# A ring of gather slots in a hybrid decoder step: seven and then nine in place of six

## The chip, the cores and the metric

The kernel runs on one core of a Trainium2 chip. The metric is the device time of one launch in microseconds (us). The engines are PE (TensorE, matmuls), VectorE (DVE), ScalarE (ACT), GpSimd (POOL) and SyncE (SP); 16 DMA engines move data between HBM and SBUF. Each engine runs its own instructions in order and waits on semaphores that others raise.

## What is computed

One layer of a decoder, in float32, for 512 prompt tokens and 64 sample tokens: windowed attention and a gated MLP side by side, a cross-attention to 256 memory tokens, and then the product-key expert mixer, in which most of the time goes:

```python
def block(xt):                                   # 128 tokens x 1024
    q = (xt @ w_pq).reshape(128, 8, 2, 128)      # 8 heads, two half keys
    s = jnp.einsum('thcd,hckd->thck', q, sub_keys)
    s1, i1 = lax.top_k(s[:, :, 0], 16)
    s2, i2 = lax.top_k(s[:, :, 1], 16)
    cand = (s1[..., :, None] + s2[..., None, :]).reshape(128, 8, 256)
    cidx = (i1[..., :, None] * 128 + i2[..., None, :]).reshape(128, 8, 256)
    top, sel = lax.top_k(cand, 16)
    idx = jnp.take_along_axis(cidx, sel, axis=-1)
    gate = jax.nn.softmax(top, axis=-1)
    h = jnp.einsum('td,thkd->thk', xt, u_tab[idx])
    a = gelu(h) * gate
    return jnp.einsum('thk,thkd->td', a, v_tab[idx])
```

Every token takes 8 x 16 experts out of 16384, each with a row of 1024 in `u_tab` and one in `v_tab`. A final RMS norm of the residual gives the outputs.

## The kernel before

The code is written out by hand for each engine (`block.sync`, `block.gpsimd`, `block.scalar`, `block.vector`, `block.tensor`), with semaphores between them; no scheduler moves anything. The tokens make five tiles of 128 rows: tile 0 holds the 64 sample tokens twice, tiles 1 to 4 the prompt. The first stage projects, attends, gates and does the cross-attention of tile 0, and ends some 358 us into the span. The expert stage follows.

**The expert stage.** It runs over 36 blocks (`BLOCKS`): four of tile 0 (two heads each, one per copy of the rows) and eight of each prompt tile (one head each). A block has 16 gathers (`TOPK`), so there are 576, counted g = 16 b + k. One gather is an indirect DMA of 128 rows of 2048 numbers, u and v together (1 MB), into a slot (`slots`, `SLOTS` = 6, gather g in slot g % 6). For each gather:

- GpSimd waits until the matmuls of gather g - 6 have read its slot (`v_used`) and issues the DMA (L492). At a block's first gather it also waits for the indices of the block (`idx_ready`).
- VectorE waits for the landing (`landed`) and takes the dot product of the u rows with the normed token rows `xn` (L1145).
- ScalarE takes the gelu (L704), multiplies with the gate (L708) and writes a 128 x 64 diagonal block (L713; six buffers, `DIAGS`).
- PE multiplies the diagonal with the v rows and adds to a PSUM accumulator in 8 matmuls (L1518), and raises `v_used`.

**Beside the gathers** each engine has other steps, at fixed gathers. For block b + 2, PE computes the queries (L1477, in pieces behind gathers 0 to 7), transposes and scores them (L1487, L1498). VectorE takes the top 16 of both key halves (`top_keys`, behind gathers 14 and 15) and, for block b + 1, of the 256 pairs (`best_pairs`, behind 2) and the expert numbers (`experts_of`, behind 4). One top 16 (`top16`) is MAX8, FIND_INDEX8, MATCH_REPLACE8 into a second array, MAX8, FIND_INDEX8 (L1062 to L1066); `chain` marks an instruction for whose end the next one waits. The cross-attention of the prompt tiles runs here too, in eight steps each (`CROSS_AT`): for tile 1 at gathers 1 to 22, for tiles 2 to 4 at 34 to 62, 66 to 94 and 98 to 126. In its first two steps PE computes scores (L1418), VectorE their maximum (L1036) one gather later, ScalarE the exponential (L653) another gather later. The last two add to the residual (`l_add`). At its end comes the norm for the experts (`ffn`, at `FFN_AT`), with a square and a root on ScalarE (L636, L638), the multiply on VectorE, eight transposes on PE (L1400) and two copies on ScalarE: for tile 1 at gathers 25 to 29, for tiles 2, 3 and 4 in blocks 8, 9 and 10. When a tile's blocks are done, VectorE adds the accumulator to the residual (`add_acc`, L1120), and `final` norms it (L720, L721, L1130, L1131) and SP stores it, for tiles 0 to 3 in blocks 12, 14, 21 and 29 and for tile 4 at the end.

**Where things lie.** `A` is 16384 columns of SBUF, `R` 24960, used over and over by stages. `xT` holds the transposed rows of all five tiles (5120 columns, `tile_T`), `xn` the normed rows of all five (5120 columns at the start of `R`). In the late cross-attention the transposed tiles 2 and 3 serve as scratch (`pT_l`, `qcT_l`).

## Time and profile before

| | |
|---|---|
| median of 3 runs | 1866.05 us (1862.79 to 1867.21) |
| the profiled execution | 1859.49 us |
| its span, first to last instruction | 1857.6 us |
| busy: PE, VectorE, ScalarE, GpSimd | 1370.5, 1161.3, 783.1, 659.4 us |
| chain that ended last: DMA, PE, ScalarE, VectorE, issue | 35%, 30%, 13%, 13%, 7% |
| mean granted TensorE clock | 0.857 |

The page cuts the span into 40 slices of 46.4 us and gives for each the DMA engines' busy share and their rate. From the ninth slice on the share stands at 9 tenths or more and the rate between 360 and 421 GB/s. An engine's idle time is put down to what released it. The chain of waits is followed back from the last instruction.

### The profile page before, as it was taken

How to read it: one execution, taken by the hardware profiler on the slowest of the kernel's cores; microseconds unless marked ns; L12 is line 12 of the kernel's file. 1: busy time of each engine (PE TensorE's matmuls, PEld its weight loads, DVE VectorE, ACT ScalarE, POOL GpSimd, SP SyncE). 2: the span in 40 equal slices, each digit the busy share in tenths (PEclk: the TensorE clock that was granted, in tenths of full speed). 3: DMA queues.
4: the chain of work that ended last, by engine and by line, in shares of the span. 5: the costliest groups of instructions: out<-in, count | busy, mean ns of one | idle time of the engine just before them, and what ended most of it. 6: DMA issues, size and time to landing. Idle time of an engine off the chain costs nothing.

```text
span 1857.6 us, 21123 instructions
## 1 busy us (share of the span) xinstructions
PE 1370.5 (74%) x6935; PEld 490.9 (26%) x6935; DVE 1161.3 (63%) x2720; ACT 783.1 (42%) x2298; POOL 659.4 (35%) x583
## 2 busy tenths in 40 slices
PE   5997989888768776676776666767777676776665
PEld 4454555632222221121111111111111111111110
DVE  1223453477676767777766667776666677666764
ACT  2202333255545455553544444444444434444443
POOL 0000000144434344444444444444444444444441
PEclk9998999999898889978788888787888878788866
DMA  9502004599999999999999999999999999999996
GB/s 338 195 1 94 8 1 161 206 401 389 384 419 360 399 408 420 413 421 421 379 421 405 420 421 417 420 402 420 421 419 418 420 412 393 412 421 421 420 419 282
DMA packets 103534, 650.27 MB, mean 350 GB/s; under 512 B 12080, under 2 KB 21040, under 8 KB 28272
## 3 DMA queue, kind: packets, MB, share of 16 engines
q0 software_dynamic: 83056, 604.28, 79.3%
q1 hardware_dynamic: 20368, 44.64, 6.6%
q8 instruction: 55, 0.90, 0.2%
q14 instruction: 55, 0.45, 0.1%
HBM read 645.67 MB, written 4.19 MB: 350 GB/s over the span
## 4 chain that ended last, share of the span: by engine, by line
DMA 35%; PE 30%; ACT 13%; DVE 13%; issue 7%; POOL 1%; SPq 0%; ACTq 0%; DVEq 0%; POOLq 0%
DMA R<-in_peer_uv,R 35%; PE ps L1180 13%; PE ps L1518 10%; DVE R L1145 5%; PE ps L1477 3%; ACT L704 3%; ACT R L713 2%; ACT L684 2%; ACT R L708 2%; ACT R L704 1%; POOL R L492 1%; DVE R L1066 1%; DVE R L1063 1%; DVE R L1065 1%; DVE R L1062 1%
## 5 line engine op out<-in xcount | busy, mean ns | idle before, releaser
L1518 PE MATMUL ps<-R 64*64 64x512 f32 x4608 | 771.9, 749 | 425.1 <-ACT R L713 424.3
L492 POOL DMA_INDIRECT R<-in_peer_uv,R x576 | 657.4, 1141 | 907.6 <-PE ps L1518 780.5
L1145 DVE CUSTOM_DVE_ANT_0 R<-R 128x1024 f32<-128x1024 f32 x576 | 699.9, 1225 | 414.2 <-DMA R<-in_peer_uv,R 403.3
L704 ACT ACTIVATE R<-R 128x1 f32<-128x1 f32 x576 | 116.1, 202 | 669.7 <-DVE R L1145 668.4
L1518 PEld LDWEIGHTS ps<-R 64*64 64x64 f32 x4608 | 137.7, 152 | 807.0 <-ACT R L713 721.1
L1477 PE MATMUL ps<-A,xT 128*128 128x256 f32 x640 | 246.6, 483 | 0.8 <-ACT xT L643 0.8
L713 ACT ACTIVATE R<-R 128x64 f32<-128x64 f32 x576 | 200.3, 348 | 53.8 <-PE ps L1518 0.7
L1477 PEld LDWEIGHTS ps<-A,xT 128*128 128x128 f32 x640 | 113.4, 215 | 284.9 <-issue 281.4
L708 ACT ACTIVATE R<-R 128x1 f32<-128x1 f32 x576 | 169.8, 295 | 21.1 <-ACT R L704 0.4
L1180 PE MATMUL ps<-A,xT 128*128 128x512 f32 (+1 forms) x320 | 120.7, 539 | 1.0 <-ACT R L531 1.0
L482 POOL MEMSET R<- 128x512 f32 x1 | 0.5, 525 | 265.6 <-PE ps L1290 265.6
L1180 PE MATMUL ps<-R,xT 128*128 128x512 f32 x160 | 73.1, 615 | 6.5 <-DVE xT L763 6.5
L1180 PEld LDWEIGHTS ps<-A,xT 128*128 128x128 f32 x320 | 60.6, 190 | 60.3 <-issue 58.3
L704 ACT ACT_TABLE_LOAD x49 | 62.9, 1283 | 0.9
L1145 DVE DVE_READ_ACCUMULATOR2_ANT R<- 128x1 f32 x576 | 47.4, 82 | 0.0
L1062 DVE MAX8 R<-R 128x8 f32<-128x128 f32 (+1 forms) x108 | 36.3, 336 | 13.2 <-ACT R L679 11.9
L1180 PEld LDWEIGHTS ps<-R,xT 128*128 128x128 f32 x160 | 31.0, 197 | 44.9 <-issue 37.3
L684 ACT ACT_TABLE_LOAD x33 | 42.3, 1283 | 0.6
L935 DVE TENSOR_TENSOR x_res<-x_res,ps 128x1024 f32<-128x1024 f32 x6 | 7.3, 1222 | 52.2 <-PE ps L1180 52.2
L1065 DVE MAX8 R<-R 128x8 f32<-128x128 f32 (+1 forms) x108 | 36.7, 340 | 3.7
L1066 DVE FIND_INDEX8 R<-R 128x8 uint32<-128x128 f32 (+1 forms) x108 | 35.6, 329 | 0.0
L1063 DVE FIND_INDEX8 R<-R 128x8 uint32<-128x128 f32 (+1 forms) x108 | 35.6, 329 | 0.0
(210 smaller groups left out, 935.1 us busy)
## 6 DMA issues: line engine op xcount, KB each, us to landing
R<-in_peer_uv,R POOLq DMA_INDIRECT x576, 10.2
A<-in_w_peer_q SPq DMA_DIRECT2D x2, 4096.0 KB, 15.3
A<-in_w_in SPq DMA_DIRECT2D x3, 2048.0 KB, 18.7
R<-in_w_out SPq DMA_DIRECT2D x1, 4096.0 KB, 13.9
xT<-in_xT SPq DMA_DIRECT2D x5, 512.0 KB, 14.3
x_res<-in_x_prompt SPq DMA_DIRECT2D x4, 512.0 KB, 13.4
A<-in_mem_kT SPq DMA_DIRECT2D x1, 2048.0 KB, 9.1
R<-in_cache_mem_v SPq DMA_DIRECT2D x8, 256.0 KB, 4.5
```

The source lines that it names most:

```text
L492: pool.indirect_dma_start(slots[g % SLOTS], None, I["peer_uv"][:, :], bass.IndirectOffsetOnAxis(ap=idx[:, b % 4, k:k + 1], axis=0)).then_i ...
L684: act.activation(gate[:, m, :], bestv, ACT.Exp, bias=negtop, accum_out=esum).then_inc(gexp_ready, 1)
L704: act.activation(hgelu[:, b % 2, col], hdot[:, b % 2, col], ACT.Gelu).then_inc(gelu_ready, 1)
L708: act.activation(coef[:, b % 2, col], gate[:, b % 4, col], ACT.Copy, scale=hgelu[:, b % 2, col])\
L713: act.activation(diag[:, g % DIAGS, :], fold[:, 0:HALF], ACT.Copy, scale=coef[:, b % 2, col])\
L1062: chain(dve.max(vals[:, 0:8], values))
L1063: dve.max_index(inds[:, 0:8], vals[:, 0:8], values)
L1065: chain(dve.max(vals[:, 8:16], rest))
L1145: dve.tensor_tensor_reduce(u_rows[g % SLOTS], u_rows[g % SLOTS], xn[:, t * D:(t + 1) * D], 1.0, 0.0, ALU.mult, ALU.add, hdot[:, b % 2, k:k ...
L1180: ins = pe.matmul(out, lhs(k), rhs(k), start=(k == 0), stop=(k == n - 1))
L1477: ins = pe.matmul(bank(4)[:, j * 256:(j + 1) * 256], tile_T(t)[:, k, :], w_pq[:, k, h * 256:(h + 1) * 256], start=(k == 0), stop=(k == KD ...
L1518: ins = pe.matmul(bank(2 * (t % 2) + q)[rows], diag[tokens, g % DIAGS, :], v_rows[g % SLOTS][tokens, c * 512:(c + 1) * 512], start=first, ...
```

## The change

The ring has seven slots up to gather 139 and nine from gather 140 on (`MORE_FROM`). `slot_of` gives each gather's slot, `held_by` the gather that had it last, and `arrivals` counts the landings in the slot. `R` and `xT` are one tensor now, with the transposed tiles at its end in another order. The room comes from three places: the normed rows `xn` are kept for two tiles at a time in place of five, and so are the transposed rows of the experts (`expert_T`), so that the norms of tiles 3 and 4 move to blocks 15 and 23; the top 16 replaces in the array itself, which takes one more wait (`chain`) for the first FIND_INDEX8; the final norm is written back over the residual, with its scratch in a transposed tile. The final gain has a place of its own and is loaded after the last late residual addition. Of the `fold` table only 64 columns are kept.

```diff
-SLOTS = 6
+SLOTS, MORE_SLOTS = 7, 9
+MORE_FROM = 20 * SLOTS
...
         def tile_T(t):
-            return v3(xT[:, t * D:(t + 1) * D], KD)
+            a = XT + (t + 1) % TILES * D
+            return v3(R[:, a:a + D], KD)
...
-        xn = R[:, 0:5120]
-        slots = [R[:, a:a + ROW] for a in (5120, 7168, 9216, 11264, 15360, 17408)]
+        def xn(t):
+            return R[:, (t % 2) * D:(t % 2 + 1) * D]
+
+        def expert_T(t):
+            return tile_T(t % 2)
+
+        slots = [R[:, a:a + ROW] for a in (5120, 7168, 9216, 11264, 15360, 17408, XT - D, 2048, XT + 3 * D)]
...
+        slot_of = [g % SLOTS if g < MORE_FROM else (SLOTS + g - MORE_FROM) % MORE_SLOTS
+                   for g in range(BLOCKS * TOPK)]
+
         def arrivals(g):
 
-            return 16 * (g // SLOTS + 1)
+            return 16 * slot_of[:g + 1].count(slot_of[g])
+
+        def held_by(g):
+
+            return max((e for e in range(g) if slot_of[e] == slot_of[g]), default=None)
...
-        FFN_AT = {t: [25, 26, 27, 29] if t == 1 else [16 * (t + 6) + i for i in (2, 6, 10, 14)]
-                  for t in range(1, TILES)}
+        FFN_AT = {t: [16 * b + i for i in at] for t, b, at in ((1, 1, (9, 10, 11, 13)), (2, 8, (2, 6, 10, 14)),
+                                                              (3, 15, (2, 6, 10, 14)), (4, 23, (2, 6, 10, 14)))}
...
-            sp.wait_ge(xn_ready, TILES)
+            sp.wait_ge(l_add, 2 * (TILES - 1))
...
-                    if g >= SLOTS:
-                        pool.wait_ge(v_used, g - SLOTS + 1)
+                    if held_by(g) is not None:
+                        pool.wait_ge(v_used, held_by(g) + 1)
                     elif g == 4:
                         pool.wait_ge(qc_done, 5)
+                    elif g == MORE_FROM:
+                        pool.wait_ge(l_add, 2 * (TILES - 1))
...
                 act.wait_ge(acc_added, t + 1)
-                act.wait_ge(u_used, tile_end(t))
-                chain(act.activation(y_out[t], xr(t), ACT.Square, accum_out=stat[:, 64 + t:65 + t]))
+                spare = tile_T(1 if t in (0, 1, 3) else 0)
+                chain(act.activation(spare, v3(xr(t), KD), ACT.Square, accum_out=stat[:, 64 + t:65 + t]))
...
                 chain(dve.max(vals[:, 0:8], values))
-                dve.max_index(inds[:, 0:8], vals[:, 0:8], values)
-                chain(dve.match_replace(rest, vals[:, 0:8], values, LOWEST))
+                chain(dve.max_index(inds[:, 0:8], vals[:, 0:8], values))
+                chain(dve.match_replace(values, vals[:, 0:8], values, LOWEST))
...
-                dve.scalar_tensor_tensor(y_out[t], xr(t), c, g_fin, ALU.mult, ALU.mult).then_inc(fin_y, 1)
+                dve.scalar_tensor_tensor(xr(t), xr(t), c, g_fin, ALU.mult, ALU.mult).then_inc(fin_y, 1)
```

In the program before, GpSimd's queue around gather 140 reads as follows; each row is a gather or a run of like gathers, with the semaphores that it waits on.

```order
L492 DMA R<-in_peer_uv,R 128x2048 [waits v_used,idx_ready]
L492 DMA R<-in_peer_uv,R 128x2048 [waits v_used] x15
L492 DMA R<-in_peer_uv,R 128x2048 [waits v_used,idx_ready]
L492 DMA R<-in_peer_uv,R 128x2048 [waits v_used] x15
L492 DMA R<-in_peer_uv,R 128x2048 [waits v_used,idx_ready]
```

In the changed program the same place, blocks 8 and 9, reads so:

```order
L507 DMA R<-in_peer_uv,R 128x2048 [waits v_used,idx_ready]
L507 DMA R<-in_peer_uv,R 128x2048 [waits v_used] x11
L507 DMA R<-in_peer_uv,R 128x2048 [waits l_add]
L507 DMA R<-in_peer_uv,R 128x2048
L507 DMA R<-in_peer_uv,R 128x2048 [waits v_used] x2
L507 DMA R<-in_peer_uv,R 128x2048 [waits v_used,idx_ready]
```

Gather 140 waits for the late residual additions in place of a slot, and gather 141 for nothing; all others wait as before, for a gather that lies further back.

ScalarE in block 9 of the program before, around the norm of tile 3 (L636, L638) between two diagonals:

```order
L713 ACTIVATE R<-R 128x64
L636 ACTIVATE R,stat<-x_res 128x1024
L638 ACT_TABLE_LOAD
L638 ACTIVATE stat<-stat,eps 128x1
L704 ACT_TABLE_LOAD
L704 ACTIVATE R<-R 128x1
```

ScalarE in block 15 of the changed program, where the same norm (L651, L653) stands now:

```order
L728 ACTIVATE R<-R 128x64
L651 ACTIVATE R,stat<-x_res 128x1024
L653 ACT_TABLE_LOAD
L653 ACTIVATE stat<-stat,eps 128x1
L719 ACT_TABLE_LOAD
L719 ACTIVATE R<-R 128x1
```

The four instructions of the norm, with the table load for the gelu behind them, moved by 96 gathers as they are; tile 4's moved from block 10 to block 23 in the same way.

## Rows read from the trace of the kernel before

**Rows 1.** Groups by line: busy, mean ns | idle before, what ended it.

```profile
L1518 PE MATMUL ps<-R 64*64 64x512 f32 x4608 | 771.9, 749 | 425.1 <-ACT R L713 424.3
L492 POOL DMA_INDIRECT R<-in_peer_uv,R x576 | 657.4, 1141 | 907.6 <-PE ps L1518 780.5
L1145 DVE CUSTOM_DVE_ANT_0 R<-R 128x1024 f32<-128x1024 f32 x576 | 699.9, 1225 | 414.2 <-DMA R<-in_peer_uv,R 403.3
...
L1063 DVE MATCH_VALUE_LOAD R<-R 128x8 f32 x108 | 9.9, 92 | 3.7
```

**Rows 2.** The gathers' DMA queue (packets, MB, share), and their time from issue to landing.

```profile
q0 software_dynamic: 83056, 604.28, 79.3%
...
DMA to landing us min/median/max: 5.4/10.2/13.8
```

**Rows 3.** The chain of waits near the end: start us, length us, what.

```profile
1815.36 10.31 DMA R<-in_peer_uv,R
...
1830.27 10.31 DMA R<-in_peer_uv,R
```

**Rows 4.** Busy us of each engine in stretches, then TensorE clock, DMA share, GB/s.

```profile
10.00:40.00 30.00, 18.88 (x71) 14.91 (x72) 5.71 (x8) 9.39 (x17) 0.00 (x0) 1.00 1.06 367
360.00:402.00 42.00, 34.37 (x207) 17.00 (x205) 26.23 (x62) 25.64 (x67) 19.33 (x18) 1.00 0.99 386
402.00:416.00 14.00, 9.02 (x53) 3.56 (x55) 10.93 (x34) 5.00 (x18) 5.81 (x5) 0.79 1.01 424
416.00:456.00 40.00, 32.88 (x190) 12.36 (x190) 27.86 (x66) 21.69 (x59) 18.95 (x16) 0.93 0.98 383
470.00:490.00 20.00, 17.23 (x93) 5.49 (x85) 9.90 (x19) 10.92 (x32) 8.90 (x8) 0.79 0.87 332
490.00:550.00 60.00, 44.79 (x244) 14.68 (x240) 45.80 (x117) 23.25 (x75) 25.81 (x23) 0.89 1.01 421
550.00:582.00 32.00, 22.35 (x118) 7.23 (x122) 20.21 (x51) 19.17 (x55) 11.66 (x11) 0.84 0.85 327
640.00:670.00 30.00, 22.14 (x121) 7.23 (x122) 17.41 (x44) 15.70 (x50) 12.57 (x12) 0.82 0.94 369
885.00:915.00 30.00, 19.68 (x101) 4.91 (x100) 18.99 (x44) 14.99 (x43) 12.54 (x12) 0.73 0.95 355
1535.00:1555.00 20.00, 11.97 (x78) 3.58 (x78) 13.51 (x27) 10.55 (x31) 9.57 (x9) 1.00 0.91 352
360.00:728.00 368.00, 279.09 (x1533) 99.01 (x1531) 259.87 (x628) 184.54 (x539) 156.93 (x140) 0.89 0.98 396
728.00:1840.00 1112.00, 777.18 (x4082) 202.51 (x4078) 768.17 (x1810) 494.76 (x1531) 498.91 (x436) 0.81 1.01 415
```

**Rows 5.** Timeline of GpSimd, VectorE and ScalarE: start, length, in brackets the idle time before.

```profile
558.59 0.94 POOL L492 DMA_INDIRECT R<-in_peer_uv,R  x1 [4.59 <-PE ps L1518]
561.49 0.69 DVE L1036 TENSOR_REDUCE stat<-ps 128x2 f32<-128x512 f32 x1 [4.45 <-PE ps L1418]
563.61 0.20 ACT L704 ACTIVATE R<-R 128x1 f32<-128x1 f32 x1 [5.38 <-DVE R L1145]
563.67 1.85 POOL L492 DMA_INDIRECT R<-in_peer_uv,R  x1 [4.15 <-PE ps L1518]
...
727.00 1.83 POOL L492 DMA_INDIRECT R<-in_peer_uv,R  x1 [0.37 <-PE ps L1518]
...
1830.27 0.94 POOL L492 DMA_INDIRECT R<-in_peer_uv,R  x1 [1.55 <-PE ps L1518]
```

**Rows 6.** The chain of waits at the norm of tile 1 on ScalarE.

```profile
435.85 1.04 ACT R L636 x2
...
438.51 1.28 ACT L704
```

**Rows 7.** VectorE's timeline within one top 16.

```profile
490.68 0.28 DVE L1063 FIND_INDEX8 R<-R 128x8 uint32<-128x128 f32 x1
490.88 0.07 DVE L1064 MATCH_VALUE_LOAD R<-R 128x8 f32 x1
```

More of the change, by code:

```diff
@@ L107, in hybrid_step @@
         x_res = sb("x_res", TILES * D)
-        xT = sb("xT", KD * NTOK)
         A = sb("A", 16384)
-        R = sb("R", 24960)
+        R = sb("R", 24960 + KD * NTOK)
         ident = sb("ident", P)
@@ new lines, in hybrid_step @@
+        g_fin = R[:, 4096:5120]
+        fold = R[:, 20480:20544]
+        diag = v3(R[:, 20544:20928], DIAGS)
+        parts = v3(R[:, 20928:20960].bitcast(U32), 2)
+        chosen = v3(R[:, 20960:20992], 2)
+        hdot = v3(R[:, 20992:21024], 2)
+        hgelu = v3(R[:, 21024:21056], 2)
+        coef = v3(R[:, 21056:21088], 2)
+        negtop = R[:, 21088:21089]
+        esum = R[:, 21089:21090]
+        rsum = R[:, 21090:21091]
+        ss = v3(R[:, 21632:21888], 2)
+        cand = R[:, 21888:22144]
@@ L228, in hybrid_step @@
+        onehot = R[:, 22144:22656]
+        q_sb = R[:, 22656:23168]
+        qT_sb = v3(R[:, 23168:23680], 4)
+        idx = v3(R[:, 23680:23744].bitcast(U32), 4)
+        gate = v3(R[:, 23744:23808], 4)
+        topv = v3(R[:, 23808:23840], 2)
+        topi = v3(R[:, 23840:23872].bitcast(U32), 2)
+        bestv = R[:, 23872:23888]
+        besti = R[:, 23888:23904].bitcast(U32)
         ssq = [stat[:, 0:2], stat[:, 2:4]]
@@ L290, in hybrid_step @@
         best_ready, gexp_ready, idx_ready = sem("best_ready"), sem("gexp_ready"), sem("idx_ready")
-        landed = [sem(f"landed{i}") for i in range(SLOTS)]
+        landed = [sem(f"landed{i}") for i in range(MORE_SLOTS)]
         gate_ready = sem("gate_ready")
@@ L487, in _ @@
                     g = b * TOPK + k
-                    if g >= SLOTS:
-                        pool.wait_ge(v_used, g - SLOTS + 1)
+                    if held_by(g) is not None:
+                        pool.wait_ge(v_used, held_by(g) + 1)
                     elif g == 4:
                         pool.wait_ge(qc_done, 5)
+                    elif g == MORE_FROM:
+                        pool.wait_ge(l_add, 2 * (TILES - 1))
                     pool.indirect_dma_start(
-                        slots[g % SLOTS], None, I["peer_uv"][:, :],
-                        bass.IndirectOffsetOnAxis(ap=idx[:, b % 4, k:k + 1], axis=0)).then_inc(landed[g % SLOTS], 16)
+                        slots[slot_of[g]], None, I["peer_uv"][:, :],
+                        bass.IndirectOffsetOnAxis(ap=idx[:, b % 4, k:k + 1], axis=0)).then_inc(landed[slot_of[g]], 16)
         @block.scalar
@@ L1099, in experts_of @@
                     last = (s - 4) * TOPK + TOPK - 1
-                    dve.wait_ge(landed[last % SLOTS], arrivals(last))
+                    dve.wait_ge(landed[slot_of[last]], arrivals(last))
                 dve.scalar_tensor_tensor(idx[:, m, :], chosen[:, 0, :], float(NKEYS), chosen[:, 1, :],
@@ L1141, in _ @@
                     g = b * TOPK + k
-                    dve.wait_ge(landed[g % SLOTS], arrivals(g))
+                    dve.wait_ge(landed[slot_of[g]], arrivals(g))
                     if g >= 2 * TOPK:
                         dve.wait_ge(gelu_ready, g - 2 * TOPK + 1)
-                    dve.tensor_tensor_reduce(u_rows[g % SLOTS], u_rows[g % SLOTS], xn[:, t * D:(t + 1) * D], 1.0, 0.0,
-                                             ALU.mult, ALU.add, hdot[:, b % 2, k:k + 1]).then_inc(u_used, 1)
+                    u = u_rows[slot_of[g]]
+                    dve.tensor_tensor_reduce(u, u, xn(t), 1.0, 0.0, ALU.mult, ALU.add, hdot[:, b % 2, k:k + 1]).then_inc(u_used, 1)
                     if b + 1 < BLOCKS:
@@ L1476, in q_mm @@
                 for j, h, k in steps[first:end]:
-                    ins = pe.matmul(bank(4)[:, j * 256:(j + 1) * 256], tile_T(t)[:, k, :],
+                    ins = pe.matmul(bank(4)[:, j * 256:(j + 1) * 256], expert_T(t)[:, k, :],
                                     w_pq[:, k, h * 256:(h + 1) * 256], start=(k == 0), stop=(k == KD - 1))
@@ L1518, in expert @@
                     ins = pe.matmul(bank(2 * (t % 2) + q)[rows], diag[tokens, g % DIAGS, :],
-                                    v_rows[g % SLOTS][tokens, c * 512:(c + 1) * 512], start=first, stop=last)
+                                    v_rows[slot_of[g]][tokens, c * 512:(c + 1) * 512], start=first, stop=last)
                 ins.then_inc(v_used, 1)
```

52 lines of the change are left out of this document (15 added, 37 removed).

## The prediction

> **What bounds the kernel now.** I read the page first: which engine waits for which, in the three costly groups. [rows 1] GpSimd, which issues the 576 gathers, sits idle 780.5 us for the PE line that frees a slot (L1518); VectorE sits idle 403.3 us until a gather has landed; PE sits idle 424.3 us for ScalarE. All wait in a ring, so none of these sums is a saving. What tells more is the rate. The gather queue moved 604.28 MB [rows 2], and the stage runs from 360 us to the last landing at 1830.27 + 10.31 = 1840.6 us [rows 3]. At the rate of an undisturbed stretch, 421 GB/s over 490 to 550 us with the DMA share at 1.01 [rows 4], those bytes need 604.28 / 0.421 = 1435 us, or 2.49 us a gather. So this stage of 1480 us is bound by DMA, and what can still be gained is the time in which it ran below 421.
>
> The last rounds show the ring when nothing disturbs it [rows 3]: a slot is issued at 1815.36 and the slot's next issue comes at 1830.27, 14.91 us later, which is 6 x 2.49. Of that 10.31 us go from issue to landing, and 4.6 us to the dot product, the gate, the diagonal and the matmul that frees the slot. The shortest landing of the run took 5.4 us [rows 2], so in the steady ring a gather spends 10.31 - 5.4 = 4.9 us queued behind others. That is the slack: work on the consuming engines may hold slots up to 4.9 us longer before the DMA queue runs dry.
>
> Some stretches use it up. I cut the stage at each dip of the page's rate row, and took for each stretch its length x (1 - GB/s / 421) [rows 4]. Before gather 140 (issued at 727.0 us [rows 5]) there are five: 3.5 us at 360 to 402, 3.6 at 416 to 456, 4.2 at 470 to 490, 7.1 at 550 to 582, 3.7 at 640 to 670: 22.1 us, against 368 x (1 - 396/421) = 21.9 by the one row of the whole stretch. After it, 1112 x (1 - 415/421) = 15.8 us, of which the largest cluster, 885 to 915, is 4.7 and the next, 1535 to 1555, 3.3. Together 37.7 us.
>
> What a dip is made of can be seen at 550 to 567 us [rows 5]. VectorE waits 4.45 us for the two score matmuls of the late cross-attention (L1418, before its maximum in L1036), ScalarE's gelu then waits 5.38 us for the dot behind it, and GpSimd waits 4.59 and 4.15 us for slots where the steady wait, at 1830 us, is 1.55.
>
> **The change, part by part.** *Seven slots up to gather 139.* Each slot adds one gather, 2.49 us, to the ring: slack 7.4 instead of 4.9. A dip gets back at most that once, and all of it if it is smaller. All five are larger, so 5 x 2.49 = 12.5 us. It counts in full only if the consumers catch up between dips; from 490 to 550 the DMA was full again while VectorE was busy 45.8 of 60 us and PE 44.8 [rows 4], a spare quarter, so they do. *Nine slots from gather 140.* Slack 4.9 + 3 x 2.49 = 12.4 us, 7.5 more; every dip behind it is below 7.5, so all 15.8 us come back. Sum so far: 28.3 us.
>
> *Waits on GpSimd's queue.* Gather 140 waits for all eight late residual additions; the last comes right behind VectorE's dot 127, and gather 139, ahead of it on the queue, already waits for PE to have done gather 132, so it costs nothing. Gather 6 loses its wait for a slot; its price is inside the first dip. The indices of the next block are ready behind the dot of its predecessor's fifth gather, twelve gathers ahead of need; nine slots stay below that.
>
> *FFN norms of tiles 3 and 4 moved* from blocks 9 and 10 to 15 and 23, since only two normed tiles are held. The same instructions, elsewhere: on ScalarE a square of 1.04 us, a table load with the root, and the table load back, from 435.85 to 438.51 + 1.28 = 439.8 [rows 6]. That 4 us was at the edge of the old slack and is far inside 12.4, so zero; without the cover it is what exceeds the slack, not more than 4 us each. VectorE's multiply and PE's eight transposes go along, and all are needed only from queries of blocks 18 and 26 on.
>
> *Top-16 in place.* The replace now waits until the index search has finished. In the trace the search's second piece runs 490.68 to 490.96 and the replace's first starts at 490.88 [rows 7], so 0.08 us of overlap go; the chained neighbour, 3.7 us idle over 108 [rows 1], adds 0.03. So 108 x 0.11 = 12 us on VectorE, 0.3 a block of 40 us; hidden by its idle time. *The rest:* final norm written back over the residual, its scratch in the transposed tiles, the final gain loaded earlier on SP's queue (with only output stores behind it, which wait for the results themselves), half a constant table. The operations and sizes are the same; zero. The tail from last landing to end, 1857.6 - 1840.6 = 17.0 us, stays.
>
> *The steady rate* I leave at 421. The rows know 424 (402 to 416 us) and, in the first loads, 367 with the share at 1.06 [rows 4]; at 424 the bytes need 1425 us, 10 less, at 367 far more, and the stretch nearest in kind is the gathers' own 421. The Trainium skill, page "DMA: Bandwidth & Descriptors", section "Bandwidth", gives 341 GB/s for 1 MB moved from HBM on this kind of queue and 425 for 16 MB. By it, with more in flight counting like a larger transfer, an estimate is 13 us less than the sum. The trace agrees with the upper figure already at six slots, so nothing is left for depth to add.
>
> **The sum.** The profiled execution took 1859.49 us, 1.9 over its span, and the median of the three runs is 1866.05, 6.6 above it. 28.3 us less: 1831 for a profiled execution, **1838** for the median.
>
> **Rivals.** *More comes back.* A dip before gather 140 consists of two or three waits, and if VectorE and PE regain a slot between them the extra gather counts twice. At most everything lost: 37.7 us, 1828. For it: GpSimd's waits at 558.59 and 563.67 are apart by two gathers' time [rows 5]. Against: no full stretch lies between them. A rate of 424 would come out at the same place.
>
> *Half comes back, since the loss is not all starvation.* In the dips the DMA share falls less than the rate: 0.99, 0.98, 0.87, 0.85 and 0.94 [rows 4]. If only the idle share is curable, the five hold 0.4, 0.8, 2.6, 4.8 and 1.8 us; with at most 2.49 each that is 8.0, and 10.4 / 22.1 of the later 15.8 is 7.4: 15 us, 1851. Against it: those windows lie right behind slot waits, where few packets are queued.
>
> *Landings lengthen with more in flight.* Each us by which the unqueued part of a landing, 5.4 us now, grows is a us less of slack. From 2.5 us on, the early 12.5 are gone while the later dips (at most 4.7, against 7.5 - 2.5 = 5.0) still fit: 15.8 us back, 1850. For it, landings reach 13.8 us; against, that is queueing, as the ring's own sum shows [rows 2, 3]. The Trainium skill, same page, section "Latency and other measured facts", says that HBM access latency goes from 0.2 us to 2 us at high load. By that rule 1.8 us of slack go, the early gain is 5 x 0.7 = 3.5 and the sum 19 us, 1847; no run here shows it, and the share of 1.01 says that the load is high already.
>
> *It doesn't do what it says:* another wait takes the slot's place on GpSimd's queue (the indices, or gather 140's). Gain zero, 1866. Against it: the index lead of twelve gathers and the place of gather 139, above; for it only that the profile names the last of several waits, so one that is met today leaves no trace.
>
> *Slower: the rate falls with depth.* With 7 to 9 gathers queued in place of 6, DMA packets to one SBUF could get in each other's way. 1% of rate is 14.3 us on 1435; it decides at 2%, where it eats the 28.3, and at 3% (408 GB/s) the gathers need 604.28 / 0.408 = 1481 us, 46 more, less 28.3: 1884. For it, the 367 GB/s of the first loads; against, landings up to 13.8 us [rows 2], 13.8 / 2.49 or five gathers in flight, in stretches that average 421.
>
> **How the numbers follow.** Forecast 1838: 0.62. More: 0.12. Half: 0.10. Longer landings: 0.04. Nothing: 0.06. Rate falls: 0.06. Range 1825 to 1855: it takes in the first four, from 1828 to 1851 with the runs' own spread of some 4 us, and leaves 0.12 out. 0.3% is 5.6 us, about what a measurement of this kernel can tell; so faster 0.88, same 0.06, slower 0.06.
>
> **What would show it.** The rate row at 419 to 421 in every slice after 728 us, including where the dips were; dips before it smaller by 2.5 us each, the one at 550 still to be seen at about 4.6. Median issue to landing in a steady stretch is 7 x 2.49 - 4.6 = 12.8 us before gather 140 and 17.8 behind it. GpSimd's steady wait stays near 1.5 us. The moved FFN steps at blocks 15 and 23 leave no mark on the rate. VectorE's idle time for landings shrinks, and its busy time per 40 us rises by the shorter stage. Wrong would be: a full share at clearly less than 421 behind gather 140; GpSimd waiting for VectorE's indices; or landings that do not lengthen, which would say that another wait holds the issue back.

## The result, and the profile after the change

| | before | after |
| --- | --- | --- |
| median, us | 1866.63 (1862.79 to 1867.45, 4 runs) | 1852.14 (1848.75 to 1854.5, 4 runs) |
| profiled execution, us | 1859.49, span 1857.6 | 1848.75, span 1846.9 |
| ratio after / before | | 0.9925, 95% interval 0.9904 to 0.9946 |

The change gains 14.5 us where 28.3 were forecast: the sign is right, the time lies inside the range, and the size is half. It is the time of the rival *Half* (1851), so the question is whether that rival's reason holds, and where the other half went.

**Groups and queues**, answering [rows 1, 2] (same columns; L507 was L492, L1161 was L1145, L1533 was L1518). GpSimd's idle time for a freed slot and VectorE's for a landing shrink a little; the bytes are the same. The last two rows, the queues that bring instructions to the engines, are new here and will matter: 0.90 MB in 55 loads are 16.4 KB each, 0.45 MB in 55 are 8.2 KB.

```profile
L1533 PE MATMUL ps<-R 64*64 64x512 f32 x4608 | 772.1, 749 | 413.7 <-ACT R L728 407.8
L507 POOL DMA_INDIRECT R<-in_peer_uv,R x576 | 645.2, 1120 | 899.1 <-PE ps L1533 768.6
L1161 DVE CUSTOM_DVE_ANT_0 R<-R 128x1024 f32<-128x1024 f32 x576 | 699.3, 1225 | 377.2 <-DMA R<-in_peer_uv,R 363.3
...
q0 software_dynamic: 83056, 604.28, 79.2%
...
q8 instruction: 55, 0.90, 0.2%
q14 instruction: 55, 0.45, 0.1%
```

**The chain near the end**, answering [rows 3]. A landing takes 17.73 us where it took 10.31, and a slot comes round in 1809.63 - 1787.29 = 22.34 us, nine times 2.48. The prediction had 17.8 and 9 x 2.49: the ring is as deep as the change says, and its pace is unchanged.

```profile
1787.29 17.74 DMA R<-in_peer_uv,R
...
1809.63 17.73 DMA R<-in_peer_uv,R
```

**Windows**, answering [rows 4] (busy us of each engine, then TensorE clock, DMA share, GB/s), and the last ones new. Behind 728 us the rate is 419 where it was 415; the dip at 885 is gone (355 before, 421 now), those at 1535 and 550 are smaller (352 and 327, now 397 and 364). And there is a new thing at the end: from 1820 us on the rate falls to 213, 28 and 11 GB/s.

```profile
360.00:402.00 42.00, 36.01 (x187) 18.82 (x188) 26.92 (x69) 22.96 (x59) 17.71 (x16) 0.88 0.92 355
...
416.00:456.00 40.00, 33.28 (x184) 12.82 (x180) 29.97 (x70) 21.59 (x59) 17.87 (x16) 0.91 1.01 419
470.00:490.00 20.00, 17.19 (x96) 6.09 (x96) 11.88 (x29) 12.14 (x38) 10.69 (x8) 0.83 0.98 379
...
550.00:582.00 32.00, 24.24 (x128) 7.52 (x131) 20.90 (x49) 18.51 (x57) 14.31 (x13) 0.82 0.92 364
640.00:670.00 30.00, 24.99 (x147) 8.75 (x146) 21.83 (x55) 14.74 (x46) 14.63 (x13) 0.86 0.96 383
885.00:915.00 30.00, 18.67 (x114) 4.92 (x110) 21.38 (x55) 13.96 (x42) 13.72 (x13) 0.88 1.01 421
1535.00:1555.00 20.00, 13.31 (x78) 2.99 (x75) 12.81 (x33) 7.69 (x27) 9.47 (x10) 0.78 1.00 397
360.00:728.00 368.00, 288.41 (x1578) 104.23 (x1578) 266.62 (x641) 187.33 (x551) 167.10 (x147) 0.88 0.99 403
728.00:1820.00 1092.00, 761.62 (x4026) 198.27 (x4030) 768.55 (x1797) 488.93 (x1511) 478.12 (x430) 0.82 1.01 419
1815.00:1820.00 5.00, 3.99 (x20) 0.63 (x20) 2.49 (x5) 1.69 (x6) 0.28 (x1) 0.50 1.02 424
1820.00:1825.00 5.00, 3.99 (x20) 0.63 (x20) 2.53 (x5) 1.69 (x6) 0.00 (x0) 0.50 0.51 213
1825.00:1830.00 5.00, 2.98 (x20) 0.56 (x20) 2.53 (x5) 1.69 (x6) 0.00 (x0) 0.84 0.07 28
1830.00:1835.00 5.00, 4.05 (x20) 0.61 (x16) 2.32 (x4) 1.69 (x6) 0.00 (x0) 0.50 0.03 11
```

In the kernel before, the same stretch of its end keeps its rate until the last landing:

```profile
1835.00:1840.00 5.00, 2.85 (x16) 0.51 (x16) 2.47 (x4) 1.69 (x6) 0.00 (x0) 0.81 1.02 423
1840.00:1845.00 5.00, 3.97 (x16) 0.61 (x16) 2.47 (x4) 1.75 (x7) 0.00 (x0) 0.53 0.18 75
```

**GpSimd**, answering [rows 5]: the two waits in the dip behind 550 us are as long as before (4.59 and 4.15 there), and the steady wait near the end is 1.54 where it was 1.55.

```profile
555.94 0.93 POOL L507 DMA_INDIRECT R<-in_peer_uv,R  x1 [4.87 <-PE ps L1533]
561.01 1.84 POOL L507 DMA_INDIRECT R<-in_peer_uv,R  x1 [4.13 <-PE ps L1533]
```

```profile
1809.63 0.94 POOL L507 DMA_INDIRECT R<-in_peer_uv,R  x1 [1.54 <-PE ps L1533]
```

**The moved FFN norms**, answering [rows 6]: the square of tile 3 now starts at 992.09 us and that of tile 4 at 1316.1, and the rate around them is full.

```profile
970.00:1000.00 30.00, 22.15 (x111) 5.78 (x112) 22.86 (x58) 16.56 (x48) 12.19 (x11) 0.72 1.01 422
...
1310.00:1345.00 35.00, 25.11 (x138) 7.60 (x138) 24.14 (x50) 19.89 (x55) 15.36 (x14) 0.85 1.01 421
```

**What the end says.** While the rate falls, VectorE still does a dot every 2.5 us (its 2.53 busy us in each 5 are two dots), and each waits for a landing. At 28 GB/s a whole gather of 1.05 MB would take 37 us. So nearly all of those gathers was there already, and what was still to come, at a share of 0.07 (1/16 is 0.06) and 28 GB/s (421/16 is 26), is the traffic of about one DMA engine of sixteen. A gather lands when its last piece has come. **The rate and the share are means over sixteen engines; the pace of the landings is that of the slowest.**

The trace names no DMA engine, but it keeps the times at which the semaphore of a slot is raised, sixteen times for each gather. In after, behind gather 380, the last of the sixteen comes 4.4 to 7.8 us behind the fifteenth (median 6.2, over the 173 gathers there that have all sixteen recorded); in before it is at most 2.2 us (median 0.4). Gathers land 2.5 us apart and no delay behind gather 140 is much over 1 us, so a lag of over 4 us cannot pass from one sixteenth to another between two gathers: the same sixteenth is late all along. That this sixteenth is one DMA engine's share is inferred.

**A ledger of landings.** A dot that waited for DMA starts as its gather lands. In steady stretches such dots are 2.485 us apart; whatever two of them are further apart is a landing delay. Summed over VectorE's timeline this gives, in us, each row from the one profiled execution of its kernel (the kernels e1 to h2 come below):

| kernel | first dot starts | delays up to gather 140 | delays behind it | last dot starts |
| --- | --- | --- | --- | --- |
| before | 363.9 | 24.9 | 25.3 | 1843.0 |
| before, profiled again | 365.7 | 27.6 | 26.1 | 1848.3 |
| after | 366.6 | 16.4 | 20.5 | 1832.3 |
| e1, more code on VectorE | 368.8 | 25.8 | 39.9 | 1863.3 |
| e2, more code on ScalarE | 368.7 | 18.8 | 25.2 | 1841.5 |
| e3, more code on PE | 368.7 | 18.7 | 19.8 | 1836.1 |
| e4, less code on VectorE | 366.9 | 18.7 | 18.3 | 1832.8 |
| e5, six slots (twice) | 368.9, 369.1 | 33.4, 31.3 | 24.4, 25.0 | 1855.5, 1854.3 |
| e6, seven slots | 366.1 | 16.6 | 23.1 | 1834.6 |
| e7, stores late | 367.2 | 17.3 | 16.4 | 1829.7 |
| e8, score steps later | 368.8 | 14.8 | 19.8 | 1832.2 |
| f1, e4 + e7 + e8 | 368.5 | 14.2 | 13.8 | 1825.4 |
| e9, six slots, old top 16 | 365.4 | 27.9 | 24.9 | 1847.1 |
| h1, after, old top 16 | 365.5 | 17.7 | 20.2 | 1832.3 |
| h2, f1 with old top 16 | 365.6 | 14.5 | 12.5 | 1821.4 |

Between the two profiles: 8.5 us back early, 4.9 late (from unrounded starts), 2.7 lost ahead of the first gather, 10.7 in all, which is the difference of the spans, 1857.6 - 1846.9. The other profile of before lies nearer to its median, and against it the change gains 11.3 early and 5.6 late and loses 1.0 at the start, 16.0 of span. The measured 14.5 lies between.

**What the late delays are made of.** VectorE's timeline of after (start, length, in brackets the idle time before) has a typical one:

```profile
838.50 1.23 DVE L1161 CUSTOM_DVE_ANT_0 R<-R 128x1024 f32<-128x1024 f32 x1 [0.77 <-DMA R<-in_peer_uv,R]
841.97 1.22 DVE L1161 CUSTOM_DVE_ANT_0 R<-R 128x1024 f32<-128x1024 f32 x1 [1.89 <-DMA R<-in_peer_uv,R]
844.45 1.23 DVE L1161 CUSTOM_DVE_ANT_0 R<-R 128x1024 f32<-128x1024 f32 x1 [1.25 <-DMA R<-in_peer_uv,R]
846.95 1.23 DVE L1161 CUSTOM_DVE_ANT_0 R<-R 128x1024 f32<-128x1024 f32 x1 [1.26 <-DMA R<-in_peer_uv,R]
```

The first gap is 3.47 us, the next are 2.48 and 2.50: the 0.98 is never made up. The rate shows nothing of it (459 GB/s from 838 to 839 us, 410 and 401 in the next two). What does fall there is one instruction load; the DMA queues from 838 to 840 us:

```profile
q0 software_dynamic: 118, 0.86, 103.1%
q14 instruction: 1, 0.01, 1.1%
```

Behind gather 140 there are 17 such marks of 0.8 to 1.0 us, some 24 gathers apart, each beside a load of queue q14: 16.4 us. Four more, together 4.2 us, stand where a finished tile's output is stored. That is the whole 20.5. If this reading is right, the added slots have nothing left to give behind gather 140.

The single packets of the kept trace show where such a mark comes from. A packet of a gather is 8.2 KB as well and takes 0.31 us (median behind gather 140). The load at 839.87 us takes 0.34, and a gather's packet that starts within 0.02 us of its end takes 0.97 in place of 0.31: 0.34 + 0.97 - 0.31 = 1.00, where the mark is 0.98. All seventeen loads have such a packet, of 0.96 or 0.97 us, right behind them. Behind most of the other loads of q14, which leave no mark here, that packet takes 0.65 to 0.69.

### The profile page after: what moved, and what is told of

Same layout as the page of the kernel before. It is cut to its first block, busy times and chain, and to the rows that moved or that the text cites. A ratio compares the mean times of both kernels' runs of the same rounds, so it can differ in the third digit from the quotient of the medians.

```text
span 1846.9 us, 21118 instructions
## 1 busy us (share of the span) xinstructions
PE 1371.2 (74%) x6935; PEld 493.1 (27%) x6935; DVE 1171.7 (63%) x2720; ACT 782.6 (42%) x2298; POOL 647.3 (35%) x583
## 4 chain that ended last, share of the span: by engine, by line
DMA 44%; PE 27%; DVE 12%; ACT 10%; issue 6%; POOL 1%; SPq 0%; ACTq 0%; DVEq 0%; POOLq 0%
DMA R<-in_peer_uv,R 44%; PE ps L1195 13%; PE ps L1533 8%; DVE R L1161 5%; PE ps L1492 2%; ACT L719 2%; ACT R L728 2%; ACT R L723 1%; ACT L699 1%; ACT R L719 1%; DVE R L1078 1%; DVE R L1081 1%; DVE R L1079 1%; DVE R L1080 1%; DVE R L1077 1%
## 5 line engine op out<-in xcount | busy, mean ns | idle before, releaser
L1533 PE MATMUL ps<-R 64*64 64x512 f32 x4608 | 772.1, 749 | 413.7 <-ACT R L728 407.8
L507 POOL DMA_INDIRECT R<-in_peer_uv,R x576 | 645.2, 1120 | 899.1 <-PE ps L1533 768.6
L1161 DVE CUSTOM_DVE_ANT_0 R<-R 128x1024 f32<-128x1024 f32 x576 | 699.3, 1225 | 377.2 <-DMA R<-in_peer_uv,R 363.3
L1533 PEld LDWEIGHTS ps<-R 64*64 64x64 f32 x4608 | 137.7, 152 | 794.7 <-ACT R L728 693.9
L1492 PE MATMUL ps<-A,R 128*128 128x256 f32 x640 | 244.4, 480 | 0.8 <-ACT R L658 0.8
L1492 PEld LDWEIGHTS ps<-A,R 128*128 128x128 f32 x640 | 112.8, 214 | 284.5 <-issue 280.8
L1195 PE MATMUL ps<-R 128*128 128x512 f32 (+3 forms) x328 | 109.3, 493 | 29.0 <-DVE R L805 20.3
L1195 PE MATMUL ps<-A,R 128*128 128x512 f32 (+1 forms) x320 | 120.7, 539 | 1.0 <-ACT R L546 1.0
L1195 PEld LDWEIGHTS ps<-R 128*128 128x128 f32 x328 | 58.7, 196 | 75.2 <-issue 60.5
L1195 PEld LDWEIGHTS ps<-A,R 128*128 128x128 f32 x320 | 60.6, 190 | 60.3 <-issue 58.3
L1161 DVE DVE_READ_ACCUMULATOR2_ANT R<- 128x1 f32 x576 | 47.2, 82 | 0.0
L1077 DVE MAX8 R<-R 128x8 f32<-128x128 f32 (+1 forms) x108 | 36.3, 336 | 16.4 <-ACT R L694 14.9
## 6 DMA issues: line engine op xcount, KB each, us to landing
A<-in_w_peer_q SPq DMA_DIRECT2D x2, 4096.0 KB, 14.6
x_res<-in_x_prompt SPq DMA_DIRECT2D x4, 512.0 KB, 13.3
```

The lines of the kernel that those rows point to most:

```text
L507: pool.indirect_dma_start(slots[slot_of[g]], None, I["peer_uv"][:, :], bass.IndirectOffsetOnAxis(ap=idx[:, b % 4, k:k + 1], axis=0)).then_ ...
L1077: chain(dve.max(vals[:, 0:8], values))
L1161: dve.tensor_tensor_reduce(u, u, xn(t), 1.0, 0.0, ALU.mult, ALU.add, hdot[:, b % 2, k:k + 1]).then_inc(u_used, 1)
L1195: ins = pe.matmul(out, lhs(k), rhs(k), start=(k == 0), stop=(k == n - 1))
L1492: ins = pe.matmul(bank(4)[:, j * 256:(j + 1) * 256], expert_T(t)[:, k, :], w_pq[:, k, h * 256:(h + 1) * 256], start=(k == 0), stop=(k == K ...
L1533: ins = pe.matmul(bank(2 * (t % 2) + q)[rows], diag[tokens, g % DIAGS, :], v_rows[slot_of[g]][tokens, c * 512:(c + 1) * 512], start=first, ...
```

## The experiments

Theory **S** (straggler): landings are paced by the slowest DMA engine; VectorE's instruction loads and the output stores delay it, each by its own price, and slots only cure the starvation. Rival **D** (depth, mean rate): the lost time is starvation of the whole queue, and more code on an engine is free while its idle time covers it. All ratios are to the kernel before, timed beside it on the same chip. The median of the kernel before was 1861.7 to 1866.6 us beside the different runs, so a difference of two medians from different runs can be off by some us, and the ratios decide.

### More code on one engine at a time

Ten (nine) waits on a semaphore that is long satisfied, ahead of each dot, each gelu or each expert matmul of the changed kernel; e4 takes VectorE's wait for the gelu away, whose purpose other waits serve already.

```
 e1   for _ in range(10):
          dve.wait_ge(xn_ready, 1)      # ahead of each dot
 e2   for _ in range(9):
          act.wait_ge(xn_ready, 1)      # ahead of each gelu
 e3   for _ in range(9):
          pe.wait_ge(xn_ready, 1)       # ahead of each expert matmul
 e4  -if g >= 2 * TOPK:
     -    dve.wait_ge(gelu_ready, g - 2 * TOPK + 1)
```

e1. 

> The changed kernel with ten already satisfied waits on VectorE ahead of each dot product, which the build packs into 5 more instructions a gather, 2880 in all (184 KB of instructions, 22.5 loads of 8 KB). Theory S: landings are paced by one of the 16 DMA engines, which also brings VectorE's instructions; each of its loads delays the landings by 0.96 us, as in the trace of the changed kernel. Expected: 22.5 x 0.96 = 21.6 us slower than the changed kernel, about 1874, with landing gaps of 3.4 us twice as often. Theory D: what was not gained was lost to consumers that hold slots; the added waits hide in VectorE's idle time of some 12 us a block, expected 0 to 3 us slower, 1852 to 1855.

e2. 

> The changed kernel with nine satisfied waits on ScalarE ahead of each gelu, again 2880 more instructions and as many bytes. Theory S: ScalarE's loads left no mark on the landing gaps in the trace, so 0 to 2 us, 1852 to 1854. Theory S2, that every engine's instruction loads delay the landings: about as much as the same instructions on VectorE, some 20 us, 1872. Theory D: 0 to 3 us.

e3. 

> The changed kernel with nine satisfied waits on PE ahead of each expert's matmuls, 2880 more instructions (11 loads of 16 KB). Theory S: 0 to 2 us, 1852 to 1854, since PE's loads left no mark on the landing gaps. Theory S2: 11 loads of twice the size, 10 to 20 us. Theory D: PE's round trip gets longer by five instructions, 0 to 3 us.

e4. 

> The changed kernel without VectorE's wait for the gelu of 32 gathers before (implied by the landing, which follows that gelu), 544 of 3066 instructions, 484 left out by the build. Theory S: 484 / 128 = 3.8 loads fewer, 3.8 x 0.96 = 3.6 us faster, about 1848.5. Theory D: 0 to 1 us.

Measured: e1 1874.75 us, 1.0052 (1.003 to 1.0074), slower than before the change; e2 1859.17, 0.9969 (0.9956 to 0.9982); e3 1853.1, 0.994 (0.9921 to 0.9958); e4 1848.58, 0.9911 (0.9884 to 0.9939). The instruction queues' rows, of e1, e2, e3 (q8) and e4 in turn, against 55 and 55 in the changed kernel:

```profile
q14 instruction: 78, 0.64, 0.1%
```

```profile
q14 instruction: 78, 0.64, 0.1%
```

```profile
q8 instruction: 66, 1.08, 0.2%
```

```profile
q14 instruction: 52, 0.43, 0.1%
```

e1 has 23 loads more and takes 22.6 us more, 0.98 a load (23.7 by the ratios). e4 has three fewer and takes 3.6 us less, where three marks are 2.9; but its interval overlaps that of the changed kernel (0.9904 to 0.9946), so its time alone shows no gain; its late delays fall by 2.2. In e1 the marks stand every 12 gathers, as here from 1391.61 to 1395.07, 3.46 us and then 2.48:

```profile
1391.61 1.23 DVE L1163 CUSTOM_DVE_ANT_0 R<-R 128x1024 f32<-128x1024 f32 x1 [0.50 <-DMA R<-in_peer_uv,R]
1395.07 1.23 DVE L1163 CUSTOM_DVE_ANT_0 R<-R 128x1024 f32<-128x1024 f32 x1 [2.23 <-DMA R<-in_peer_uv,R]
1397.55 1.23 DVE L1163 CUSTOM_DVE_ANT_0 R<-R 128x1024 f32<-128x1024 f32 x1 [1.25 <-DMA R<-in_peer_uv,R]
```

That VectorE stands still for its code is no explanation: a VectorE that merely started one dot late would make it up at the next, whose gather would lie ready. D falls. e3's eleven PE loads cost nothing that can be told, as S said. The 33 PE loads behind gather 140 in after take 0.9 to 1.1 us each, 35.0 in all, more than all late delays together (20.5), so they cannot all stand in the sixteenth that is late. **e2 missed**: S expected 0 to 2 us, and it cost 7.0 us for 23 loads (8.2 by the ratios). Its marks are 0.66 us every 13.3 gathers, 0.050 us a gather, against VectorE's 0.96 every 24, 0.040. 0.66 is about what the packets say: a load of 0.31 and 0.69 in place of 0.31 for the packet behind it. So S holds in a wider form: ScalarE's loads also delay landings, but stay hidden as long as another engine is further behind; doubled, they overtake it. That they ride on another DMA engine than VectorE's is inferred from this, not seen.

The Trainium skill, page "Runtime: NRT & Kernel Launch", section "Instruction fetch mechanics", says of an engine's code that crossing a block boundary is "mostly hidden". For PE these runs agree; for VectorE, in the changed kernel, each load costs 0.96 us of the kernel's time, and the measurement decides.

### Depth by itself

```
 e5  SLOTS, MORE_SLOTS = 6, 6
     MORE_FROM = 96 * SLOTS
 e6  SLOTS, MORE_SLOTS = 7, 7
```

e5. 

> The changed kernel with six slots for all gathers, all else of the change kept. Theory S: of the gain, 8.5 us before gather 140 and 4.9 behind it came from the slots, as the landings of the two traces show, so both go: 1852 + 13.4 = 1865.5, the time before, and the rest of the change (top 16 in place, moved norms, final norm in place) costs nothing. Rival R: the rest costs something that the slots paid for (the first gather starts 2.6 us later in the changed trace): 1868 or more.

e6. 

> The changed kernel with seven slots for all gathers. Theory S: behind gather 140 the landings of the changed kernel are late only by VectorE's instruction loads and by the stores, which no slot removes; what six slots lost there beyond that, 4.9 us, came from holds at most 2.5 us over their slack, so seven slots do nearly what nine do: 0 to 1 us slower than nine, 1852 to 1853. Rival P, that each slot behind gather 140 gives its share: two thirds of 4.9 lost, 1855.4, with landing gaps that six slots had at gathers 204 to 209 and 238 to 241 still there.

Measured: e5 1867.88 us, 1.0017 (1.0001 to 1.0032); e6 1851.84, 0.9938 (0.9916 to 0.996). Seven slots throughout give all that can be told from the whole change; the two slots more behind gather 140 add 0.0013, 2.4 us, within the intervals (2.6 us by the ledger, 23.1 against 20.5). And the rest of the change is not free with six slots: slower than before, and 4 to 8 us more of early delays than in the two profiles of before.

### Stores and score steps

e7 holds the output stores, on SP's queue, until the last gather has landed. e8 puts the score steps of the second to fourth late tile one gather later on VectorE and ScalarE, so that VectorE does not wait for PE as at 561 us [rows 5].

```
 e7  +sp.wait_ge(landed[slot_of[BLOCKS * TOPK - 1]], arrivals(BLOCKS * TOPK - 1))
 e8  ScalarE: -lambda i: 2 if i < 2 else 1
              +lambda i, t: (2 if t == 1 else 3) if i < 2 else 1
     VectorE: -lambda i: 1
              +lambda i, t: 2 if i < 2 and t > 1 else 1
```

e7. 

> The changed kernel with all output stores held back until the last gather has landed. Theory S: in a stage paced by one DMA engine at its full rate, each byte of other traffic on it adds its time: the four early stores move 1.84 MB, 4.4 us at 421 GB/s, and disappear under the tail of 15 us: 1852.1 - 4.4 = 1847.7. Theory D, slots held by consumers set the pace: stores are hidden, 0.

e8. 

> The changed kernel with the two score steps of the late cross-attention further apart for tiles 2 to 4: VectorE takes the maximum two gathers behind PE's scores in place of one, ScalarE the exponential three in place of two. Theory S: before gather 140 the landings are late by 16.4 us, of which 6 are VectorE's loads and the rest round trips of these steps (gathers 46 to 49, 66 to 84, 110 to 119). With the wait of VectorE for PE gone, 3 to 5 us come back: 1847 to 1849. Rival: the round trip waits somewhere else, on PE or ScalarE, 0 to 1 us.

Measured: e7 1845.07 us, 0.9899 (0.9875 to 0.9922); e8 1846.19, 0.9896 (0.9872 to 0.9919). Both intervals overlap that of the changed kernel (0.9904 to 0.9946), and by the ratios the gains are 4.9 and 5.4 us, where the medians say 7.1 and 5.9. What carries e7 is the ledger: the late delays fall from 20.5 to 16.4, just the 4.1 of the stores. The store of tile 1 is issued at 976.48 us in after; the dots that waited for DMA around it, first in after and then in e7, are five gathers apart, 13.62 and 12.42 = 5 x 2.48 us:

```profile
973.82 1.22 DVE L1161 CUSTOM_DVE_ANT_0 R<-R 128x1024 f32<-128x1024 f32 x1 [1.26 <-DMA R<-in_peer_uv,R]
...
987.44 1.23 DVE L1161 CUSTOM_DVE_ANT_0 R<-R 128x1024 f32<-128x1024 f32 x1 [1.16 <-DMA R<-in_peer_uv,R]
```

```profile
974.69 1.23 DVE L1162 CUSTOM_DVE_ANT_0 R<-R 128x1024 f32<-128x1024 f32 x1 [1.25 <-DMA R<-in_peer_uv,R]
...
987.11 1.23 DVE L1162 CUSTOM_DVE_ANT_0 R<-R 128x1024 f32<-128x1024 f32 x1 [0.19 <-DMA R<-in_peer_uv,R]
```

A store of 0.5 MB at 421 GB/s would be 1.25 us for all engines, so this cost is plain traffic, moved to the end where the queue is empty. Of e8's 5.4 us the ledger shows 1.6 early and 0.7 late; the rest is not explained and may be noise.

### Three edits together, and the kernel before once more

f1 is e4, e7 and e8 in one kernel; the other run is the kernel before, unchanged.

f1. 

> The changed kernel with three edits together: VectorE's wait on the gelu's semaphore ahead of each dot left out (484 instructions fewer), the output stores held until the last gather has landed, and the score steps of the second to fourth late tile one gather later on VectorE and ScalarE. Theory S (landings are paced by the slowest DMA engine, and what delays them are VectorE's code loads, output stores and slots that come late): the three gains stand in different places and add up, 3.6 + 7.0 + 5.9 = 16.5 us off 1852.1, so 1836 (1833 to 1839). Rival D (the stage is bound by the mean rate, 421 GB/s, which slices behind 728 us already show at nine slots): nothing left to gain there but the early dips, at most 5.9, so 1846 or more.

Before, again. 

> The kernel before, profiled once more. Its first gather lands at 363.9 us in the profile that stands ahead of the prediction, the changed kernel's at 366.6, with TensorE at half clock around 174 to 184 us. If the change causes that (theory C), this profile shows full clock there and a first landing within 0.6 us of 363.9; if it differs from one execution to the next (theory V), the first landing may come 2 to 4 us later here too, between 366 and 369.

Measured: f1 1841.3 us, 0.9874 (0.9853 to 0.9895): below D's 1846 in all six executions, clear of the changed kernel's interval, and short of the 1836 that S expected. The late part came as expected, 20.5 to 13.8, which is the stores' 4.2 and three loads fewer of 0.96. Early it gave 2.2 and not 5.9, and its first dot is 1.9 later. The 16.5 us that S added up were differences of medians, each known to some 4 us, and it took their errors along.

The kernel before took 1864.95 us, and its first gather landed at 365.65, not 363.9. The windows from 173 to 185 us of before as in [rows 4], of this second profile of it, and of after differ in TensorE's granted clock: 0.93, which is 2.4 GHz for nearly all of it, then 0.56 and 0.52, which is 1.2 GHz for nearly all of it. In all three TensorE had been busy for 25.80 to 25.82 of the 33 us before.

```profile
173.00:185.00 12.00, 8.67 (x85) 7.07 (x84) 5.35 (x9) 5.04 (x11) 0.00 (x0) 0.93 0.47 160
```

```profile
173.00:185.00 12.00, 9.78 (x61) 7.17 (x62) 3.60 (x6) 2.65 (x5) 0.00 (x0) 0.56 0.43 146
```

```profile
173.00:185.00 12.00, 10.05 (x59) 7.24 (x59) 3.17 (x4) 2.35 (x4) 0.00 (x0) 0.52 0.41 142
```

So most of the 2.7 us is a difference between executions, which the kernel before has as well; 0.4 to 1.0 remains for the change.

### The top 16 in place

e9 is e5 with the old top 16 (replaced values in a tile of their own); h1 is the changed kernel, and h2 f1, with the replaced values in the first columns of the tile that the expert selection writes afterwards.

```
 +rest = onehot[:, 0:values.shape[1]]          # e9: tiles of their own
  chain(dve.max(vals[:, 0:8], values))
 -chain(dve.max_index(inds[:, 0:8], vals[:, 0:8], values))
 -chain(dve.match_replace(values, vals[:, 0:8], values, LOWEST))
 -chain(dve.max(vals[:, 8:16], values))
 -return dve.max_index(inds[:, 8:16], vals[:, 8:16], values)
 +dve.max_index(inds[:, 0:8], vals[:, 0:8], values)
 +chain(dve.match_replace(rest, vals[:, 0:8], values, LOWEST))
 +chain(dve.max(vals[:, 8:16], rest))
 +return dve.max_index(inds[:, 8:16], vals[:, 8:16], rest)
```

e9. 

> The changed kernel with six slots throughout, and besides with the top 16 as before the change: the replaced values go to a tile of their own, so the replace does not wait for the index search. With six slots alone (in-place top 16) it took 1867.88 us, 1.0017 of the kernel before. Theory T (the in-place top 16 is what the rest of the change costs, with no slack behind six slots): 0.41 us ahead of the first gather and some 2 to 3 us in the early dips come back, so 0.9995 to 1.0005 of the kernel before, about 1865, with early delays in the landings of 25 to 28 us as before. Rival N (the top 16 hides behind VectorE's idle time, as predicted): only the 0.4 us, ratio 1.0015, early delays of about 33 us as with six slots alone.

e5 again. 

> The changed kernel with six slots throughout, once more, beside the run with the old top 16 on the same chip, for the comparison of the two: 1.0017 of the kernel before by the first look (1.0001 to 1.0032), with the first landing at 368.9 us. If the first stage differs from one execution to the next (theory V), its profile may show the first landing near 366 us instead.

h1. 

> The changed kernel, seven and nine slots as they are, with the replaced values of each top 16 in the first columns of the tile that the expert selection uses afterwards, so that the replace does not wait for the index search. Theory H (the added slots hide the longer top 16; only its 0.4 us ahead of the first gather show): 1851.7 us, 0.9923 of the kernel before, early delays about 16 us as in the changed kernel. Rival E (it lengthens the early dips with seven slots too, as with six): 3 to 4 us back, 1848 to 1849, 0.9905 to 0.991, early delays of 12 to 13 us.

h2. 

> The three edits together (fewer VectorE instructions, stores behind the last landing, score steps one gather later), which took 1841.3 us, 0.9874 of the kernel before, and the old top 16 besides. Theory H: 0.4 us, 0.987, 1841. Rival E: 3 to 4 us, 0.9855, 1838.

Measured: e9 1863.99 us, 0.9999 (0.9988 to 1.001), and e5 beside it 1868.63, 1.0014 (1.0002 to 1.0026); h1 1847.59, 0.9929 (0.9915 to 0.9942), h2 1837.27, 0.9866 (0.985 to 0.9881). With six slots the in-place top 16 is what the rest of the change costs: without it the kernel is the one before, in time and in early delays (27.9). The two intervals overlap a little, and part of the 4.6 us between the medians (twelve executions each, on one chip) is the later first dot, whose cause is open; what speaks for the top 16 are the early delays, 3.4 and 5.5 us less without it. With seven and nine slots it costs nothing that can be told (0.9929 against 0.9925, early delays 17.7 against 16.4). The longer chain is the predicted one; the rows of after that answer [rows 7] show the replace's first piece 0.03 us behind the end of the search (488.10 + 0.29), where it started 0.08 ahead of it. From its first MAX8 to its last FIND_INDEX8 a top 16 of 128 values takes 1.81 us in after and 1.67 in h1, 0.14 more, where the prediction had 0.11:

```profile
488.10 0.29 DVE L1078 FIND_INDEX8 R<-R 128x8 uint32<-128x128 f32 x1
488.42 0.09 DVE L1079 MATCH_VALUE_LOAD R<-R 128x8 f32 x1
488.50 0.28 DVE L1079 MATCH_REPLACE8 R<-R 128x128 f32<-128x128 f32 x1
```

H holds in both (h2 against f1: 0.9866 and 0.9874). h2 is the fastest version measured, 24.4 us below the kernel before beside it (1861.68), where the changed kernel is 14.5 below; the two intervals do not meet.

## Why the prediction was half right

**The early step was right, a little too large.** Five dips, 2.49 us each, 12.5 us: the ledger gives 8.5 or 11.3, by the profile of before that one takes. Dip by dip, with the prediction's own measure: the one at 550 loses 32 x (1 - 364/421) = 4.3 us, and 4.6 was to be left of it; at 470 to 490, 2.0 (1.7 was to be left); at 416 to 456, 0.2 (1.1); at 640 to 670, 2.7 (1.2). The first, 360 to 402, loses 6.6, more than the 3.5 before, since that window begins with the later first landing. Over the whole stretch that measure leaves 368 x (1 - 403/421) = 15.7 of 21.9, so 6.2 came back. e9 against h1, both with the old top 16, shows the slots without the rest: 27.9 down to 17.7, 10.2. With the top 16 in place, e5 against e6, it is 33.4 or 31.3 down to 16.6, more than the 12.5, as the seventh slot then also hides the longer top 16.

**The late step failed: "every dip behind it is below 7.5, so all 15.8 us come back".** In the rate they nearly did: 1092 x (1 - 419/421) = 5.2 us are lost behind 728 where it was 15.8. But the landings gained 4.9 only. The step turned the mean rate of sixteen DMA engines into a pace of landings. Its 15.8 were the engines' mean idle time; what set the time were 25.3 us of landing delays in before and 20.5 in after. Of the 20.5, 16.4 are VectorE's instruction loads and 4.2 output stores, on which a slot has no hold. In before the marks beside VectorE's loads come to some 9 us only: several loads leave none, and those show with more slots. The dots beside the load at gather 472, and that load in the DMA queues (from 1581 to 1582 us), in before:

```profile
1580.91 1.23 DVE L1145 CUSTOM_DVE_ANT_0 R<-R 128x1024 f32<-128x1024 f32 x1 [1.03 <-DMA R<-in_peer_uv,R]
1583.38 1.23 DVE L1145 CUSTOM_DVE_ANT_0 R<-R 128x1024 f32<-128x1024 f32 x1 [0.89 <-DMA R<-in_peer_uv,R]
...
q14 instruction: 1, 0.01, 2.1%
```

and in after (the load from 1569 to 1570 us):

```profile
1569.01 1.23 DVE L1161 CUSTOM_DVE_ANT_0 R<-R 128x1024 f32<-128x1024 f32 x1 [0.79 <-DMA R<-in_peer_uv,R]
1572.39 1.23 DVE L1161 CUSTOM_DVE_ANT_0 R<-R 128x1024 f32<-128x1024 f32 x1 [1.80 <-DMA R<-in_peer_uv,R]
...
q14 instruction: 1, 0.01, 2.0%
```

The step is 2.47 us in before and 3.38 in after, for the same gather. So the slots took some 12 us of starvation (25.3 less 9 for the loads and 4.2 for the stores, if the stores cost there what they do in after), and some 7 of it went to loads that starvation had covered; 4.9 were left. With seven slots throughout (e6) the late delays are 23.1, so the seventh slot gives about half of the 4.9. The rate that came back was the other engines running ahead, as far as the ring lets them: the bytes moved ahead of landed gathers are mostly 0.5 to 1.4 MB in before and grow from 0.8 MB at gather 139 to 3 to 4 MB behind gather 380 in after. They pay it back at the end, from 1820 us on: 5 x (1 - 213/424) + 5 x (1 - 28/424) + 2.3 x (1 - 11/424) = 9.4 us below full rate until the last landing, against 3.0 x (1 - 75/424) = 2.5 in before.

**"The rest: zero" was right here and not in general.** The in-place top 16 is hidden by the seventh slot, and with six it costs 0.0015 to 0.0018, 3 us. The prediction priced it at 0.3 us a block against VectorE's idle time on average; with six slots the cost stands in the early delays (31.3 and 33.4 against 27.9), so the average did not cover it there. Which wait passes it on is not shown. The moved FFN norms leave no mark, as predicted. The tail is unchanged, 14.6 us from the start of the last dot to the end in both; the prediction took 17.0 from the last landing in the chain, which is the gather before the last, on both sides alike.

**The starting point.** The profiled execution of before had TensorE at 0.93 at 173 to 185 us and began its gathers 1.8 us earlier than its second profile, so the step from its span to the median held some luck. This moves the comparison of the two profiles, not that of the medians.

**The rivals.** *Half* gave the time, but its reason, that only the idle share is curable, is not what the runs show: the late delays stand in stretches with a share of 1.01 and 421 GB/s. *Landings lengthen* and *rate falls with depth* are out: a landing takes 17.73 us, as the ring's sum says, and slices behind 728 reach 421 and 422. *It doesn't do what it says* is out by the same landing. *More* is out.

**What stays open.** The first dot starts at 365.4 to 365.7 us in the four later profiles with the old top 16, and with it in place at 366.1 to 367.2 in four and at 368.5 to 369.1 in seven. Some 0.4 of this is the longer top 16 ahead of the first gather. Whether the change makes the later group likelier, or it is chance, these runs do not settle. That one fixed DMA engine carries VectorE's loads is inferred, as said. A load of 8.2 KB costs 0.96 us on one engine's share, where 8.2 KB at 26 GB/s are 0.3: the rest is the packet behind it, which takes 0.97 in place of 0.31, and why it does is not explained. Nor is it shown how starvation covers a load in before; that a late engine catches up while the others find no slot is the likely reading.

## What to carry to other kernels

In a stage that DMA bounds, take the pace from the landings (the starts of the instructions that wait for them), and not from the mean rate: the rate can come back in full while the landings do not. Price each delay of a landing by what causes it, and let a deeper ring cure the starvation alone; as a check, look whether the rate falls to a sixteenth at the end of the stage while landings still come. And count the instructions of every engine there, even satisfied waits on an engine with idle time.
